# Hybrid decoder layer: the scaling of x by its norm moved from DVE to Pool

### Which function is being tuned?

```python
def rmsnorm(x, g):
    xf = x.astype(jnp.float32)
    xf = xf * lax.rsqrt(jnp.mean(xf * xf, axis=-1, keepdims=True) + RMS_EPS)
    return xf.astype(x.dtype) * g

def hybrid_layer(x, norm_g, w_in, b_in, ...):
    hn = rmsnorm(x, norm_g)                       # (4, 2048, 2048)
    proj = hn @ w_in + b_in                       # 19504 columns
    (q, kc, vc, ks, vs, kw, vw, g_nsa, z_attn,
     u, c_c, c_b, z_conv, g_merge) = jnp.split(proj, cuts, axis=-1)
    ...                                           # sparse attention and short convolution
    y = gm[:, :, 0] * y_attn + gm[:, :, 1] * y_conv
    return x + y @ w_o
```

### Which lines change?

DVE keeps the inverse (`inverse`) and the products with `norm_g` (`gained`). The scaling moves to Pool, which does the 16 tiles in order, with the load of panel 0 ahead of tile 0, that of panel 1 ahead of tile 7, and those of panels 2 and 3 ahead of tile 8. The waits of the scaling are the same as before: the inverse, and the transposes of the tile two earlier. The waits inside `load` are unchanged.

```diff
         def dve_program(dve):
-            def normed(tt):
+            def inverse(tt):
                 dve.wait_ge(s_rms, tt + 1)
                 dve.reciprocal(out=stat[:, 32 + tt:33 + tt], in_=stat[:, 16 + tt:17 + tt]).then_inc(s_rstd, 1)
-                if tt >= 2:
-                    dve.wait_ge(s_tr, 2 * (tt - 1))
-                dve.wait_ge(s_rstd, tt + 1)
-                dve.tensor_scalar(out=xn[tt % 2], in0=xb[tt % 4], scalar1=stat[:, 32 + tt:33 + tt], scalar2=None,
-                                  op0=ALU.mult).then_inc(s_xn, 1)
...
-            normed(0)
+            inverse(0)
             dve.wait_ge(d_cA, 16)
             for tt in range(16):
 
                 gated = tt + 1 in X_BEHIND
                 if tt + 1 < 16 and not gated:
-                    normed(tt + 1)
+                    inverse(tt + 1)
                 gained(tt)
                 if gated:
-                    normed(tt + 1)
+                    inverse(tt + 1)
...
+            def normed(tt):
+                if tt >= 2:
+                    pool.wait_ge(s_tr, 2 * (tt - 1))
+                pool.wait_ge(s_rstd, tt + 1)
+                pool.tensor_scalar(out=xn[tt % 2], in0=xb[tt % 4], scalar1=stat[:, 32 + tt:33 + tt], scalar2=None,
+                                   op0=ALU.mult).then_inc(s_xn, 1)
...
             upto = index["vv", 7, 0]
-            k = 0
+            load(0)
+            for tt in range(16):
+                if tt == 7:
+                    load(1)
+                if tt == 8:
+                    load(2)
+                    load(3)
+                normed(tt)
+            k = 4
             while after[k] is None or after[k] < upto:
                 load(k)
                 k += 1
```

### What did one profiled run look like?

How to read it: one execution, slowest core, us unless ns; L and a number is a source line. 1 busy time by engine, 2 the same in 40 slices (tenths; PEclk the granted TensorE clock), 3 DMA queues, 4 the chain that set the end, 5 groups by cost and what they waited for, 6 DMA issues and landing times.

```text
span 1979.3 us, 32473 instructions; the slowest of 8 cores (1972.8 to 1979.3 us)
## 1 busy us (share of the span) xinstructions
PE 1908.9 (96%) x12066; PEld 1079.6 (55%) x12066; DVE 559.9 (28%) x1485; ACT 569.5 (29%) x972; POOL 280.5 (14%) x355
## 2 busy tenths in 40 slices
PE   4999999999999999899999999999999999999998
PEld 3444465575575576565445555555444444444687
DVE  5320013324333333534111333332111111111225
ACT  4421215655655655354212000011100001111013
POOL 1001112102112211112111111111111111111200
PEclk9999999999999999899999999999999999999999
DMA  9936625004214211345867777676767677676974
GB/s 230 228 43 68 65 35 52 11 13 44 23 23 44 23 23 23 44 44 54 96 71 79 74 77 77 73 80 72 76 74 84 71 78 76 74 81 87 241 104 150
DMA packets 242105, 147.57 MB, mean 75 GB/s; under 512 B 39456, under 2 KB 236448, under 8 KB 238752
## 3 DMA queue, kind: packets, MB, share of 16 engines
q0 software_dynamic: 235760, 110.17, 52.1%
q1 hardware_dynamic: 6192, 35.31, 5.4%
HBM read 247.24 MB, written 8.39 MB: 129 GB/s over the span
## 4 chain that ended last, share of the span: by engine, by line
PE 93%; DVE 3%; issue 2%; ACT 1%; POOL 0%; DMA 0%; DVEq 0%; SPq 0%; ACTq 0%; POOLq 0%
PE psum L386 92%; PE psum L397 1%; DVE sb_hT L822 1%; DMA sb_R<-xctx 0%; DVE sb_KV L986 0%; DVE sb_oc L905 0%; ACT sb_ex L714 0%; ACT sb_oc L707 0%; POOL sb_ex L1107 0%; DVE sb_R L813 0%; ACT sb_pT L728 0%; DVE sb_KV L983 0%; DVE sb_sm L901 0%; DVE sb_imp L912 0%; POOL sb_pT L1099 0%
## 5 line engine op out<-in xcount | busy, mean ns | idle before, releaser
L386 PE MATMUL psum<-sb_hT,sb_pan 128*128 128x512 bf16 (+2 forms) x4096 | 880.0, 365 | 9.9 <-DVE sb_hT L822 7.6
L386 PEld LDWEIGHTS psum<-sb_hT,sb_pan 128*128 128x128 bf16 x4096 | 399.3, 98 | 413.8 <-issue 19.9
L386 PE MATMUL psum<-sb_hT,sb_KV 128*128 128x512 bf16 (+2 forms) x2048 | 407.8, 360 | 0.0
L386 PE MATMUL psum<-sb_R,sb_KV 128*128 128x512 bf16 (+1 forms) x1328 | 320.4, 350 | 2.7 <-ACT sb_oc L707 1.1
L386 PEld LDWEIGHTS psum<-sb_hT,sb_KV 128*128 128x128 bf16 x2048 | 199.9, 98 | 200.9
L728 ACT ACTIVATE sb_pT<-psum 128x512 bf16<-128x512 f32 x392 | 233.5, 597 | 240.2 <-PE psum L386 239.4
L648 ACT ACTIVATE sb_KV<-psum,sb_cA 128x512 f32<-128x512 f32 (+2 forms) x144 | 92.4, 642 | 689.9 <-PE psum L386 689.8
L386 PE MATMUL psum<-sb_KV,sb_pT 128*128 128x129 bf16 x1728 | 170.8, 222 | 2.4 <-POOL sb_pT L1099 2.1
L386 PEld LDWEIGHTS psum<-sb_R,sb_KV 128*128 128x128 bf16 x1328 | 130.4, 98 | 71.2 <-issue 4.6
L386 PEld LDWEIGHTS psum<-sb_KV,sb_pT 128*128 128x128 bf16 x1728 | 133.1, 99 | 65.6 <-issue 6.0
L1090 POOL DMA_DIRECT2D sb_pan<-w_in x116 | 102.1, 887 | 445.0 <-PE psum L386 410.6
(11 more groups left out here) (108 smaller groups left out, 1078.2 us busy)
## 6 DMA issues: line engine op xcount, KB each, us to landing
sb_pan<-w_in POOLq DMA_DIRECT2D x82, 512.0 KB, 8.7
sb_KV<-w_in POOLq DMA_DIRECT2D x54, 512.0 KB, 10.0
sb_R<-xctx SPq DMA_DIRECT2D x8, 1024.0 KB, 8.3
sb_KV<-xctx SPq DMA_DIRECT2D x8, 1024.0 KB, 13.5
sb_pan<-w_in POOLq DMA_DIRECT2D x32, 256.0 KB, 6.5
sb_pan<-p_conv POOLq DMA_DIRECT2D x16, 512.0 KB, 9.0
sb_KV<-p_attn POOLq DMA_DIRECT2D x16, 512.0 KB, 9.0
sb_hT<-xctx SPq DMA_DIRECT2D x8, 1024.0 KB, 13.3
```

Source lines behind the costliest of these rows:

```text
L386: return pe.matmul(out, lhsT=lhsT, rhs=rhs, start=start, stop=stop, skip_group_check=True)
```

### How fast was the old version?

| what | value |
|---|---|
| times of three runs | 1979.87, 2292.5, 2302.21 us |
| profiled execution | 1980.92 us, span 1979.3 us |
| TensorE matmul busy | 1908.9 us, 96% |
| DVE busy | 559.9 us, 28% |
| ScalarE busy | 569.5 us, 29% |
| Pool busy | 280.5 us, 14% |
| chain that ended last | TensorE 93%, DVE 3%, issue 2%, ScalarE 1% |

### What happened to the run time?

Slower: a run takes 1.2% more time than it did.

The changed kernel took 2002.08, 2003.79 and 2004.84 us, where the kernel before took 1979.87 and 1979.94: a ratio of 1.0117, 95% interval 1.01 to 1.0134, some 23 us slower. Runs in which the cores of a die were held at a lower clock (here 2171.04 us after, 2292.5 and 2302.21 before) are left out of all medians and ratios. The profiled execution took 2002.08 us, with a span of 2000.5 us against 1979.3.

The account below looks back on a forecast made before the run. TensorE was taken to bound the kernel, at 96% of the span. From the profiled 1980.9 us, 0.4 us for tiles 4 to 7 and 0.5 for a stall at tile 8 gave about 1982 us, range 1976 to 1990.

Parts of the forecast that it names:

- Pool's price: Pool's scaling of one tile: 0.65 us per 512 elements, four times that 2.6 us as upper estimate for 2048; 2.3 us taken.
- The first four tiles: Tiles 0 to 3: tile 3's scaling starts some 0.4 us earlier but takes 1 us longer; net about zero.
- Tiles 4 to 7: Stage before TensorE's long block: tile 6's scaling, panel 1's load, tile 7's chain end at 49.9 for 49.54; 0.4 us lost.
- From tile 8 on: Behind tile 8: a tile has 4.35 us, more than Pool needs for its scaling.
- The late requests of panels and x: Panel 1's load moves from 35.83 to 42.4 us, panels 2, 3 and x tile 8 some 6 later; stall 0 to 3, counted 0.5.
- the first 50 us: Start of the kernel, first eight x tiles: the only part where TensorE waits for other engines, and where the change acts.
- The way named as the strongest to slower: Pool's scaling takes 4 us meeting DVE's traffic, delaying both stages about 5 us and tile 8 about 5 more: 1991 us.

### Why was the prediction wrong?

Predicted were 1982 us, between 1976 and 1990; the changed kernel took 2003.79 us (median). It stayed within 2% as forecast, which says little for the reasoning: some 23 us were lost where 1 was forecast. The main cause of the slowdown: Pool takes 5.44 us to scale one tile of 2048 elements a row, where DVE took 1.29, and TensorE cannot transpose and project a tile before that. With Pool scaling only a quarter of each tile (1.56 us) and everything else as changed, the kernel took 1981.42 us, a ratio to the kernel before of 1.000 (0.999 to 1.001); the whole change has 1.0117 (1.01 to 1.0134).

- **The duration was taken from another operation; that is the step that failed.** The prediction read Pool's price from the rows of an affine select, 0.65 us for 512 elements, called four times that an upper estimate (2.6 us) and worked with 2.3; it measured 5.44. In a run with other instructions in the scaling's place the select of 2048 took 1.91 us, so the estimate did bound the select; but the multiplication takes 2.53 ns per element and was never in the trace of before. No row showed Pool multiplying, and an operation of the same engine and name prefix is no bound for it.
- **The first four tiles were said to cost nothing.** With 5.44 us the four scalings run from 11.05 to 32.76 us without a gap, and the first projections start at 37.22 in place of 28.19 us. Some 1.9 us of that are a later landing of x tile 0 on that core, not the change.
- **Tiles 4 to 7 were said to cost 0.4 us.** The chain was named rightly: tile 6's scaling, panel 1's load, tile 7's scaling, half its transposes, its products. In it stand 5.44 us for a scaling in place of 2.3, and tile 6's scaling begins at 49.48 us where 40.1 was said: tiles 4 and 5 run one behind the other from 36.72 to 47.58, and Pool then stands 1.90 us for tile 6's inverse, which DVE makes behind tile 4's products. From 49.48 the chain runs through the load at 54.87, tile 7's scaling at 56.70, its transposes at 62.41 and its products at 63.53 to TensorE's block at 66.03, where it was 49.69 before. The stage lost 7.3 us on top of the first.
- **From tile 8 on Pool was said to have time enough, 4.35 us a tile.** It needs 5.44, so TensorE waits about 0.92 us for each tile and goes at Pool's pace, 5.43 us a tile: 6.4 us in this stage. With Pool scaling only tiles 8 to 15 and all loads in time, the kernel took 1991.34 us and kept that pace; with Pool scaling only tiles 0 to 7 and the loads late it took 1996.25 us, and the pace was 4.34.
- **The late requests of panels and x were mis-sized little.** 0.5 us was counted, up to 3 thought possible. With a quarter of the scaling TensorE waited 1.16 us for tile 8, and 1.47 us with DVE scaling the tiles from 8 on. In the full change this wait does not show: ScalarE took tile 8 at 89.09 us right behind its own work, and the 2.19 us ahead of the transposes are Pool's.
- **TensorE was said to wait for other engines only in the first 50 us.** The trace of before has 28.2 of its 70.4 us without a matmul there; the rest lies later, such as the 2.30 us ahead of 117.39. Little hung on it: that wait is 2.27 us in the changed kernel.
- **The way named as the strongest to slower was the wrong one.** It had Pool at 4 us when it meets DVE's traffic, and 1991 us. Pool was dearer than that with no one in the way: the two scalings from 36.72 us took 10.86 us while DVE stood idle until 46.89, the two from 21.92, with DVE's products among them, 10.84. DVE's pairs of products took about 2.35 us before and after. The Trainium skill (SBUF — State Buffer, section "Who interferes with whom") states that a DVE instruction with at most one SBUF input and in no 2-port mode does not contend with Pool; the products read PSUM and one SBUF operand, and the trace agrees with those numbers.

The Trainium skill (GPSIMD Engine Reference, section "4.1 Engine selection") says of elementwise work on Pool that one-input operations are roughly at line rate and two-input ones about twice as slow as on DVE. The traces disagree for the multiplication, and the measurement decides: it takes 5.44 us against DVE's 1.29, a factor of 4.2, and still 5.36 us with the factor given as an immediate.

What moved off DVE was worth nothing where it counted. DVE's 20.3 us came free, but DVE spent them, and more, waiting for TensorE's transposes: 10.28 us ahead of tile 4's products, 4.66 and 4.88 ahead of those of tiles 6 and 7.

### What carries over to other kernels?

Price an operation that moves to another engine by a row of that operation on that engine; where the profile has none, neighbours of the same engine are no bound, and the range has to say so (here a copy and a multiplication of the same size differ by 2.9 times). In a chain that feeds TensorE tile by tile, compare the new duration with the interval between tiles (4.35 us here): as soon as it is longer, the loss is the difference times the tiles (6 × 1.08 us here), and at the start, where TensorE has nothing else to do, the first tile's longer time comes on top. An engine that also issues loads delays them by all that it computes ahead of them, here panel 1 by 19 us; no wait of TensorE for a panel followed from it.

### What did the runs show of the hardware that was not expected?

Pool multiplies 2048 elements a row by a scalar in 5.36 to 5.44 us on average, whether the input is float32 or bf16, packed or every second element, and whether the factor is an immediate or read from memory; a copy from float32 to bf16 of the same size takes 1.90 us and an affine select 1.91. The durations hardly vary, 5.43 to 5.49 us over the 16 scalings of a core.

The same matmuls behind the same wait can take two times. The first 128 of the w_o stage:

```profile
1856.41 15.80 PE L386 MATMUL psum<-sb_pan,sb_KV 128*128 128x256 bf16 x128 [2.13 <-DVE sb_KV L1040]
...
1880.17 14.13 PE L386 MATMUL psum<-sb_pan,sb_KV 128*128 128x256 bf16 x128 [1.96 <-DVE sb_KV L1035]
```

The upper line is of the kernel before, at a mean granted clock of 0.89, so partly at the lower of the two levels; the lower line is of the changed kernel, at 1.00, the upper level throughout. In the kernel before five of the eight cores took 15.80 us and three 14.13, behind waits of 1.96 or 2.13 us in both groups; in the changed kernel all eight took 14.13 behind 1.96. So the wait's length does not decide it, and what does is not shown.
